# First feed-forward of a hybrid encoder layer: two phases over all 1024 tokens with 512-token products, in place of two passes of 512 tokens with 256-token products

### What is the reference?

```python
D_MODEL, SEQ, D_FF = 1024, 1024, 2816
def rms_norm(x, g):
    return x * lax.rsqrt(jnp.mean(x * x, axis=-1, keepdims=True) + EPS) * g
def swiglu_ffn(x, g, w_in, w_out):
    h = rms_norm(x, g)
    gate, up = jnp.split(h @ w_in, 2, axis=-1)
    return (jax.nn.silu(gate) * up) @ w_out
def trunk_layer(x, pe, mixer, ffn1, mix_g, merge_w, ffn2, ple):
    x = x + 0.5 * swiglu_ffn(x, *ffn1)      # the part that the change rewrites
    h = rms_norm(x, mix_g)
    o_a, o_b, state = mixer(h)              # two attention branches, with projections of h
    x = x + merge_branches(h, o_a, o_b, *merge_w)
    x = x + 0.5 * swiglu_ffn(x, *ffn2)
    return x + per_layer_embedding(x, pe, *ple), state
```

### What does the change do?

The first feed-forward has two phases over all 1024 tokens. In the first, every group's gate and up products are made for both halves at once (blocks of 512 features by 512 tokens; the first group again with ordinary products), and the gated product of each group is stored in device memory (`hid_dram`). The norm's factor per token is no longer in the operand: products are taken of `x` times the gain, and VectorE multiplies the gate's results and the gated value by the factor (`own_rows`, `two_rows`). The operands take the place of `x` on the chip, so `x` is loaded again at the end of the phase. In the second phase, groups 0, 9 and 10 are projected by ordinary products and groups 1 to 8, taken by twos, by the seven-product scheme (16 units of 42 matmuls, four pairs of feature tiles by four pairs of groups), with operands and weight blocks loaded and combined for each. The first group's TensorE work starts without the statistics; the filler matmuls between them (`BETWEEN`) go. The norm behind the feed-forward is redone for both halves (16 squares and sums in place of 8).

The diff, cut to its core: added lines, in the order constants, TensorE, VectorE, GpSimd, DMA queue. The lines that they replace are in the functions printed above.

```diff
+X_ORDER = [(0, k) for k in range(KD)] + [(1, (k + KH) % KD) for k in range(KD)]
+PLAIN_ORDER = [(0, 0), (1, 0), (0, 1), (1, 1)]
...
+            def first_group(n):
+                slot, half = PLAIN_ORDER[n]
+                e = 2 * n
+                for step in range(KD):
+                    _, k = X_ORDER[KD * half + step]
+                    pe.wait_ge(h2_lo_done, KD * half + step + 1)
+                    if (slot, half, step) == (0, 1, 5):
+                        first_stats(1)
+                    for tile in range(2):
+                        if half == 0 and step % KH == 0:
+                            pe.wait_ge(pair_lo_done, 4 * slot + 2 * (step // KH) + tile + 1)
+                        if step == 0:
+                            free_bank(e + tile)
+                        weights, cols = PLAIN_PAIR[tile][k // KH], slice(k % KH * P, (k % KH + 1) * P)
+                        mm = three(psum[:, (e + tile) % BANKS, :], (pair_hi[slot][:, weights, cols], x_part(half, k, 0)),
+                                   (pair_lo[slot][:, weights, cols], x_part(half, k, 1)), step == 0, step == KD - 1)
+                        if step == KD - 1:
+                            mm.then_inc(psum_full, 1)
+            def product(n, number, e, hi, lo, parts, rows):
+                block, source = PAIR_ORDER[n]
+                if n in (2, 3, 4):
+                    pe.wait_ge(step_read, 3 * number + n - 1)
+                if n in OPENS:
+                    free_bank(e + PAIR_BANK[n])
+                for k in range(rows):
+                    cols = slice(k * P, (k + 1) * P)
+                    mm = three(psum[:, (e + PAIR_BANK[n]) % BANKS, :], (hi[:, block, cols], parts[source][:, 0, k, :]),
+                               (lo[:, block, cols], parts[source][:, 1, k, :]), n in OPENS and k == 0, k == rows - 1,
+                               onto=n not in OPENS)
+                if n < 6:
+                    mm.then_inc(step_full, 1)
+                else:
+                    mm.then_inc(psum_full, E_PAIR)
+            def hidden_pair(q):
+                for n, (_, source) in enumerate(PAIR_ORDER):
+                    if n < 4:
+                        pe.wait_ge(pair_lo_done, 4 * q + n + 1)
+                    if q == 2 and source in (T1, T2, T3, T4):
+                        pe.wait_ge(h2_lo_done, 2 * KD + [T1, T2, T3, T4].index(source) + 1)
+                    if n == 6:
+                        pe.wait_ge(quarter_done, 3 * (q - 2) + 2)
+                    product(n, q - 2, pair_at(q), pair_hi[q % 2], pair_lo[q % 2], h2, KH)
+            def out_unit(u):
+                c, j = divmod(u, KH)
+                for n, (_, source) in enumerate(PAIR_ORDER):
+                    if n < 4:
+                        pe.wait_ge(pair_lo_done, 4 * (2 + N_HIDDEN + u) + n + 1)
+                    if j == 0:
+                        pe.wait_ge(operand_lo_done, 7 * c + OPERANDS.index(source) + 1)
+                    if n == 6:
+                        pe.wait_ge(third_read, u + 1)
+                    r = unit_ring(u)
+                    product(n, N_HIDDEN + u, E_UNIT[u], unit_hi[r], unit_lo[r], operand[(c + 1) % 2], 2)
+            def out_plain(i):
+                pe.wait_ge(hid_lo_done, i + 1)
+                for n in range(E_OUT):
+                    m, t = divmod(n, 2)
+                    u, ev = 2 * i + m // KH, E_PLAIN[i] + n
+                    if n % KD == 0:
+                        pe.wait_ge(out_lo_done, u + 1)
+                    free_bank(ev)
+                    for k in range(2):
+                        cols, tokens = slice(512 * k + P * (m % KH), 512 * k + P * (m % KH + 1)), slice(CW * t, CW * (t + 1))
+                        mm = three(psum[:, ev % BANKS, :], (out_hi[u][:, cols], hid_hi[i][:, k, tokens]),
+                                   (out_lo[u][:, cols], hid_lo[i][:, k, tokens]), k == 0, k == 1)
+                    mm.then_inc(psum_full, 1)
...
+            def ffn1():
+                first_group(0)
...
+                first_group(1)
+                first_stats(0)
+                first_group(2)
+                first_group(3)
+                for q in range(2, 2 + N_HIDDEN):
+                    hidden_pair(q)
+                out_plain(0)
+                for u in range(N_UNITS):
+                    out_unit(u)
+                out_plain(1)
+                out_plain(2)
...
+            def x_lo(n):
+                t, k = X_ORDER[n]
+                dve.wait_ge(h2_hi_done, n + 1)
+                dve.scalar_tensor_tensor(x_part(t, k, 1), x_raw(t, k), gain[:, k:k + 1], x_part(t, k, 0).bitcast(F32),
+                                         ALU.mult, ALU.subtract).then_inc(h2_lo_done, 1)
+            def x_scale(n):
+                t, k = X_ORDER[n]
+                dve.wait_ge(h2_hi_done, n + 1)
+                dve.wait_ge(square_done, n + 1)
+                dve.tensor_scalar(x_raw(t, k), x_raw(t, k), gain[:, k:k + 1], None, ALU.mult).then_inc(scaled, 1)
+            def differences(k):
+                dve.wait_ge(scaled, 3 * KH + k + 1)
+                b12, b22 = x_raw(1, k), x_raw(1, KH + k)
+                t1, t2, t3 = (h2_raw[source][:, 1, k, :] for source in (T1, T2, T3))
+                dve.tensor_tensor(t1, b12, x_raw(0, k), ALU.subtract).then_inc(turned_t, 1)
+                dve.wait_ge(turned_t, 3 * k + 1)
+                dve.tensor_tensor(t2, b22, t1, ALU.subtract).then_inc(turned_t, 1)
+                dve.tensor_tensor(t3, b22, b12, ALU.subtract).then_inc(turned_t, 1)
+                dve.tensor_tensor(x_part(1, k, 1), b12, x_part(1, k, 0).bitcast(F32), ALU.subtract).then_inc(h2_lo_done, 1)
...
+            def first_gates(half):
+                dve.wait_ge(rstd_done, half + 1)
+                dve.wait_ge(psum_full, 4 * half + 2)
+                bank, cols = 4 * half, slice(CW * half, CW * (half + 1))
+                dve.tensor_tensor(silu_gate[:, :, cols], psum[:, bank:bank + 2, :], two_rows(half), ALU.mult).then_inc(psum_free, 2)
...
+            def first_part():
+                x_lo(0)
+                for n in range(1, 3 * KH):
+                    x_lo(n)
+                    x_scale(n - 1)
+                x_scale(3 * KH - 1)
+                x_scale(3 * KH)
+                for k in range(KH):
+                    if k + 1 < KH:
+                        x_scale(3 * KH + k + 1)
+                    differences(k)
+                first_inverse(0)
+                first_gates(0)
...
+            def hidden_pair(q):
+                number, e, g = q - 2, pair_at(q), q // 2
+                is_gate, last = q % 2 == 0, q == 1 + N_HIDDEN
+                out = silu_gate if is_gate else prod
+                def read(n):
+                    step, bank = QUARTER_FROM[n]
+                    if n == 0:
+                        dve.wait_ge(step_read, 3 * number + 3)
+                        dve.wait_ge(psum_free, pair_end(q - 1))
+                    dve.wait_ge(step_full, 6 * number + n + 4)
+                    dve.tensor_tensor(quarter(out, n), steps[:, step, :], psum[:, (e + bank) % BANKS, :],
+                                      ALU.add).then_inc(quarter_done, 1)
+                    if is_gate:
+                        dve.wait_ge(quarter_done, 3 * number + n + 1)
+                        dve.tensor_tensor(quarter(out, n), quarter(out, n), own_rows(QUARTERS[n][1]), ALU.mult).then_inc(gate_scaled, 1)
+                read(0)
+                if last:
+                    plain_hid_lo(0)
+                else:
+                    block_lo(dve, q + 1, 0)
+                    block_lo(dve, q + 1, 1)
+                read(1)
+                if last:
+                    plain_out_lo(0)
+                else:
+                    block_lo(dve, q + 1, 2)
+                    block_lo(dve, q + 1, 3)
+                read(2)
+                if is_gate:
+                    dve.wait_ge(psum_full, e + E_PAIR)
+                    dve.tensor_tensor(quarter(out, 3), psum[:, e % BANKS, :], own_rows(QUARTERS[3][1]), ALU.mult).then_inc(psum_free, E_PAIR)
+                    before = 4 + 8 * (g - 1)
+                    for n in range(4):
+                        dve.wait_ge(sig2_done, 2 + 4 * (g - 1) + n + 1)
+                        dve.tensor_tensor(quarter(out, n), quarter(out, n), quarter(prod, n), ALU.mult).then_inc(gated, 1)
+                    for n in range(4):
+                        dve.wait_ge(gated, before + n + 1)
+                        dve.tensor_tensor(quarter(out, n), quarter(out, n), own_rows(QUARTERS[n][1]), ALU.mult).then_inc(gated, 1)
+                    return
+                for n in range(3):
+                    dve.wait_ge(quarter_done, 3 * number + n + 1)
+                    dve.wait_ge(gated, 4 + 8 * g)
+                    dve.tensor_tensor(quarter(out, n), quarter(out, n), quarter(silu_gate, n), ALU.mult).then_inc(prod_done, 1)
+                dve.wait_ge(psum_full, e + E_PAIR)
```

(182 more changed lines are left out.)

1138 lines of the change are left out of this document (442 added, 696 removed).

### Where does the old version spend its time?

The page is one execution under the profiler, slowest core; times in us unless marked ns, Lnnn a source line. Parts: engine busy times, 40 slices in busy tenths (PEclk is TensorE's granted clock), DMA queues, the critical chain, the costliest instruction groups (busy, mean ns, idle before and its releaser), DMA issues.

```text
span 1141.6 us, 19797 instructions; the slowest of 8 cores (1133.6 to 1141.6 us)
## 1 busy us (share of the span) xinstructions
PE 1114.6 (98%) x8036; PEld 1016.7 (89%) x8036; DVE 770.5 (67%) x1165; ACT 459.6 (40%) x844; POOL 453.9 (40%) x319
## 2 busy tenths in 40 slices
PE   7999999999999999999999999999999999999998
PEld 6889989999999998999999999887777777999998
DVE  5887777778787897777878777964786554333213
ACT  4555444444446354444444444703323455100002
POOL 1666545655552455655555551321231462000000
PEclk8999999999999999999999999999999989999999
DMA  8333322223323122223322331322465653888883
GB/s 244 108 111 111 109 95 93 88 98 111 111 95 128 67 100 93 89 97 112 110 80 106 111 129 38 113 76 95 146 214 170 179 174 100 272 277 284 273 279 128
DMA packets 46450, 154.60 MB, mean 135 GB/s; under 512 B 5652, under 2 KB 8796, under 8 KB 45764
## 3 DMA queue, kind: packets, MB, share of 16 engines
q1 hardware_dynamic: 46104, 153.24, 40.7%
q10 hardware_dynamic: 256, 0.10, 0.1%
HBM read 148.08 MB, written 6.35 MB: 135 GB/s over the span
## 4 chain that ended last, share of the span: by engine, by line
PE 76%; DVE 15%; issue 3%; POOL 2%; DMA 2%; ACT 2%; SPq 0%; DVEq 0%; ACTq 0%; POOLq 0%
PE psum L549 51%; PE psum L743 13%; DVE gate_lo L484 3%; PE psum L865 3%; DVE other_lo L484 3%; DVE head_root L1632 2%; PE psum L810 2%; PE psum L912 1%; PE psum L840 1%; PE psum L824 1%; DVE x L1441 1%; DVE prod L1400 1%; DVE b_raw L1357 1%; DMA x<-x_t 1%; PE psum L715 1%
## 5 line engine op out<-in xcount | busy, mean ns | idle before, releaser
L549 PE MATMUL psum<-h_hi,other_hi 128*128 128x256 f32 x608 | 173.7, 286 | 7.6 <-DVE prod L1400 7.4
L549 PE MATMUL psum<-h_hi,gate_hi 128*128 128x256 f32 x608 | 174.1, 286 | 5.3 <-DVE gate_lo L484 2.2
L549 PE MATMUL psum<-h_lo,gate_hi 128*128 128x256 f32 x608 | 173.0, 285 | 0.0
L549 PE MATMUL psum<-h_hi,gate_lo 128*128 128x256 f32 x608 | 173.0, 284 | 0.0
L549 PE MATMUL psum<-h_lo,other_hi 128*128 128x256 f32 x608 | 172.0, 283 | 0.0
L549 PE MATMUL psum<-h_hi,other_lo 128*128 128x256 f32 x608 | 171.9, 283 | 0.0
L1441 DVE SCALAR_TENSOR_TENSOR x<-psum,x 128x512 f32<-128x512 f32 x176 | 117.4, 680 | 17.9 <-PE psum L549 17.6
L549 PEld LDWEIGHTS psum<-h_hi,other_hi 128*128 128x128 f32 x608 | 116.5, 192 | 11.4 <-DVE prod L1400 10.5
L549 PE MATMUL psum<-hid_hi,w_hi 128*128 128x512 f32 x320 | 124.7, 390 | 0.0
L549 PE MATMUL psum<-hid_lo,w_hi 128*128 128x512 f32 x320 | 124.7, 390 | 0.0
L549 PE MATMUL psum<-hid_hi,w_lo 128*128 128x512 f32 x320 | 124.5, 389 | 0.0
(11 more groups left out here) (277 smaller groups left out, 2353.6 us busy)
## 6 DMA issues: line engine op xcount, KB each, us to landing
plain<-plain_units SPq DMA_DIRECT2D x69, 512.0 KB, 4.9
gate_raw<-ffn_units SPq DMA_DIRECT2D x44, 512.0 KB, 4.6
other_raw<-ffn_units SPq DMA_DIRECT2D x44, 512.0 KB, 4.4
w_raw<-ffn_units SPq DMA_DIRECT2D x44, 512.0 KB, 3.3
w_raw<-plain_units SPq DMA_DIRECT2D x31, 512.0 KB, 5.0
raw<-plain_units SPq DMA_DIRECT2D x10, 512.0 KB, 4.8
x<-x_t SPq DMA_DIRECT2D x16, 256.0 KB, 11.5
w_raw<-split_units SPq DMA_DIRECT2D x7, 512.0 KB, 3.3
```

The source lines that it names most:

```text
L549: mm = pe.matmul(out, w, m, start=first and n == 0, stop=last and n == 2, skip_group_check=onto)
```

### What were the times without the change?

| | |
|---|---|
| time, median of 3 executions | 1169.44 us (1168.82 to 1170.25) |
| span of the profiled execution, core 2 | 1141.6 us (cores: 1133.6 to 1141.6); its own device time is not recorded apart from the three above |
| busy, share of the span | TensorE 98%, weight loads 89%, VectorE 67%, ScalarE 40%, GpSimd 40% |
| chain that ended last | TensorE 76%, VectorE 15%, issue 3%, GpSimd 2%, DMA 2%, ScalarE 2% |
| HBM read, written | 148.08 MB, 6.35 MB |
| granted TensorE clock, 20 to 30 us, then 100 to 720 us | 0.83, then 1.00 |

### What happened to the run time?

Run time went up by 1.0%.

| | before | after |
|---|---|---|
| time, median | 1169.13 us (4 executions, 1167.56 to 1170.25) | 1181.22 us (4 executions, 1179.81 to 1200.1) |
| ratio, 95% interval | | 1.0104 (1.0085 to 1.0124) |
| profiled execution, own time and span | not recorded, 1141.6 us | 1179.81 us, 1178.0 us |
| TensorE, VectorE, ScalarE, GpSimd busy | 98, 67, 40, 40% | 94, 62, 33, 30% |
| HBM read, written | 148.08 MB, 6.35 MB | 129.21 MB, 17.88 MB |

What follows compares the result with a forecast made beforehand. TensorE was taken to bound the first feed-forward: 47 us less matmul work and a start 14 us earlier give 61 us; waits of 38 to 40 us against 21 before leave about 42, so 1127 us, between 1105 and 1150.

Steps and rivals of the forecast that it cites:

- The matmuls: First feed-forward on TensorE: 2832 matmuls of 512 columns, 642 us, replace 689 us of mixed widths, 47 us less.
- The start: Start of first feed-forward: first product near 11 us, 14 us earlier; waits for VectorE's 16 tiles give back 8 to 12.
- The hidden pairs: Gate and up pairs: weights ready at 16.5 to 17 us, needed at 16.3; half a us in 20 pairs, 10 us.
- Between the phases: Between the first feed-forward's phases: operands, stored groups and weights come late, 6 us of waits.
- The output units: Seven-product output projection: 9.5 us of TensorE against 10 to 11 us of VectorE per unit, 12 us of waits over all.
- The sum: Whole first feed-forward: waits total 38 to 40 us against 21 before, leaving about 42 us of the ideal 61 us.
- The base: Whole kernel: the time before, 1169 us, from which the 42 us gain was taken to reach 1127 us.
- The rival that the forecast gave a small chance: VectorE and GpSimd slow each other, 2 us per pair, 3 us per output unit; near 1175 us; slower had 0.07.

### Why was the prediction wrong?

The forecast was 1127 us, 42 us faster; measured were 1181.22 us against 1169.13 us, 1.0% slower. Step by step:

- *The matmuls.* Right. 512-column matmuls follow each other every 0.227 us: 19 of the 20 hidden pairs took 19.04 us each, as 84 x 0.2267 gives. With those pairs put back to 256 columns alone they took 407.4 us instead of 387.9. The 47 us less of TensorE work are real.
- *The start.* The first product was forecast near 11 us and came at 11.0 us, before the norm's statistics, as planned. But the first group then lost 20.9 us, where 8 to 12 were forecast: 11 us of waits and 7 us of a granted clock of 0.89. The sum took 0.68 us for each of VectorE's operations. VectorE was busy 28.2 of the 29 us from 11 to 40 us, with GpSimd busy 25.8: its multiplications by the gain took 1.0 to 1.5 us each, where one took 0.47 us later, and three of its subtractions with two SBUF inputs took 1.66 to 1.77 us each (42 to 47 us), where later ones took 0.69 us. The head start of 13.7 us was lost there.
- *The hidden pairs.* 10 us of waits were forecast, for a chain of weights that would be late in each pair. TensorE had no wait at all in 19 of the 20: GpSimd's combinations took 1.29 to 1.63 us in the mean, where the sum had 2.16 us, a figure taken beside the busier VectorE of before (busy 78% from 100 to 300 us, where it is 58% from 100 to 463 us after). The 7.0 us lost are all in the first pair, 3.6 us of a wait for VectorE's reading of the steps and 3.4 us of a lower clock. That the total came near 10 us is luck.
- *Between the phases.* 6 us forecast, 6.9 us measured on core 4. The chain was the one described: hidden group stored, unit loaded, combined, split.
- *The output units.* This is the step that failed. They were put at 10 to 11 us each, 12 us over the phase, by a sum of VectorE's operations. They took 12.2 us each: 43.6 us lost on core 4, of which 27.9 us are waits of TensorE for additions and about 12 us a mean granted clock of 0.94, since the clock drops after such waits. Two things were wrong. The durations: VectorE was busy 11.0 us in a unit, because the new additions and the weight subtractions have two SBUF inputs and took 942 to 958 ns in the mean beside GpSimd's (their medians are 682 and 691 ns, single ones up to 2.9 us). And the overlap: the sum takes VectorE for a pipe that is always full, but it stood idle for 20 us of the 196, 15 of them until ScalarE had copied a step, while TensorE waited for it at other moments. With GpSimd's operand subtractions cut to a few columns, and nothing else of the unit's work removed, the units took 176.9 us instead of 195.9 us (mean of the cores). With VectorE's additions of the copied steps cut instead they took 184.1 us: 25 us less work, 12 us less time. With one bank read moved ahead of the next weights they took 189.1 us; with that and the short GpSimd subtractions, 172.3 us.
- *The norm behind the feed-forward.* It is redone for both halves of the tokens in place of one, and the sum had no term for it. From the first values product to the first product of the core's own tokens the kernel before took 54.0 to 55.6 us, the changed one 57.5 to 60.7 us; on core 4 2.45 us of that is a wait for VectorE to split the values' weights.
- *The sum.* The terms of 8 to 12, 10, 6 and 12 us add up to 36 to 40 us, not 38 to 40; that changes nothing in the outcome.
- *The base.* The forecast subtracted 42 us from a time of 1169 us and took the clock of the profile, 1.00, for granted. That profile is of an execution of about 1143 us (its span and the 1.8 us that lie between span and time in the changed kernel: an estimate).

The rival that the forecast gave a small chance, that VectorE and GpSimd slow each other, 2 us in each pair and 3 us in each unit, had the mechanism of the units: they lost 2.7 us each, against TensorE's own 9.5 us. The pairs lost nothing of the kind.

The main cause of the measured outcome: the 47 us of TensorE work saved and the earlier start, 61 us in all against the kernel before, are eaten by waits of TensorE for VectorE and GpSimd and by the lower clock around them, 78 us against 21, of which the output units hold 44. The largest part of those that one experiment takes away, 19 us, comes from GpSimd's wide subtractions beside VectorE's work. On the core whose clock stayed up the feed-forward ends at 731.4 us, against 728.3 to 735.0 us before.

The 12 us by which the kernel is slower lie behind that, and are explained in part. The values start 1 us later in the mean of the cores with an undisturbed clock and 4 us later on the last core (739.1 against 735.0), which had a stretch of 0.81 in its output units. From there on the cores at a clock of 1.00 need 407.4 and 411.7 us where those of before needed 405.3 us in the mean; with one bank read moved, which leaves everything behind the feed-forward alone, eight cores needed 410.4 to 415.7 us. Some 5 us of this lie in the norm and the values named above, and no run takes them apart. The late stretch of 0.81, which both kernels have, comes on top: the six cores with it needed 440.4 us in the mean. Core 0 of the profiled execution needs 441 us, core 4 needs 407:

```profile
1000.00:1130.00 130.00, 130.00 (x934) 130.00 (x933) 29.50 (x103) 12.12 (x32) 0.00 (x0) 0.81 0.73 229
```

```profile
1000.00:1130.00 130.00, 130.00 (x1125) 130.00 (x1124) 32.66 (x114) 13.41 (x36) 0.00 (x0) 1.00 0.79 263
```

These are 1000 to 1130 us of core 0 and of core 4 (granted clock third from the end): dense matmuls of the same stages, at 0.81 and at 1.00. By the two cores without it, the stretch costs 26 to 36 us here; in executions of the kernel before it made cores about 28 us later. Whether it costs more in the changed kernel the runs do not show, and what starts it stays open. It came with 256-column pairs and with 512-column ones, with pauses and without, and was missing in some executions of each of these, though in none of the four of the changed kernel. The Trainium skill has a candidate, "TensorE: Matmul & The Clock Gate", section "Seeing it yourself": a peak-current limit that takes a whole die to 13/16 of 2.4 GHz once three of its cores run dense matmuls. The value agrees, 0.81, and in one execution with the two edits to the units, all four cores of one die were at 0.81 from end to end. The condition does not fit the other traces: before, all eight cores ran dense matmuls for 700 us at 1.00, and after, cores 4 and 5 stayed at 1.00 while 6 and 7 of the same die were at 0.81.

### What carries over to other kernels?

When work is moved from TensorE to additions and subtractions between tiles in SBUF, do not cost them by the bare duration of one: take it from rows where GpSimd is as busy as it will be, and then look at which read of a bank stands behind them in VectorE's order. A saving on TensorE counts only as far as the engines that feed it keep within the new, shorter stage. And where two engines need about the same time and wait for each other within the stage, the longer sum is not its length: a unit of 9.5 us of TensorE beside 11 us of VectorE took 12.2 us. And before subtracting a saving from a measured time, look whether the profile is of an execution that took that time.

### What did the runs show of the hardware?

- Two VectorE subtractions of 512 columns with both inputs in SBUF took 4.03 us while GpSimd subtracted in SBUF, against about 1.3 us else. Beside a busy GpSimd multiplications with one SBUF input took up to 1.5 us too, against 0.47 us else. Additions with one PSUM input took 0.68 to 0.69 us all the time.
- A wait of TensorE costs more than its length. 16 pauses, 59.9 us of waits, made a core 92 us slower (1229.2 against 1137.1 us), and the granted clock from 100 to 300 us fell from 1.00 to 0.91. Right behind the 6.72 us wait ahead of the first output unit the granted clock was 0.50, the level of 1.2 GHz (492 to 496 us, clock third from the end):

```profile
492.00:496.00 4.00, 4.00 (x9) 3.13 (x10) 4.00 (x5) 2.68 (x4) 3.77 (x5) 0.50 0.88 251
```

- 512-column float32r matmuls came every 0.227 us and 256-column ones every 0.120 us at a granted clock of 1.00: per column the wide one is 5% cheaper.
- With the granted clock at 0.80 in the mean instead of 0.93, the stage in which TensorE waits for VectorE took 202.0 us instead of 195.9 us; from 521 to 680 us, core 6 and then core 4 (granted clock third from the end):

```profile
521.00:680.00 159.00, 148.09 (x537) 118.99 (x538) 141.35 (x164) 67.31 (x112) 76.12 (x58) 0.79 0.28 86
```

```profile
521.00:680.00 159.00, 137.54 (x571) 109.03 (x570) 145.84 (x173) 72.87 (x119) 79.17 (x60) 0.97 0.29 87
```
